# Two attentions in a float32 trunk: a longer lag between the stages of a head, and row sums from a column of ones

## The diff under test

The value buffer gets a 65th column of ones for each head, so that the product gives the row sum beside the 64 output columns; the exponential no longer accumulates it, and VectorE takes the reciprocal out of PSUM and scales both token tiles with one instruction. The transposition of a head moves from one step behind its scores to two, the value product and the division from two to three. ScalarE copies the transposed probabilities before the step's exponential instead of behind it. VectorE makes the low parts of an output chunk one step later and ahead of the step's division.

```diff
--- before.py
+++ after.py
@@ -96,7 +96,7 @@
 SPLIT = 4
 
 
-TURN_LAG, PV_LAG, OUT_LAG, SPREAD_LAG = 1, 2, 2, 4
+TURN_LAG, PV_LAG, OUT_LAG, SPREAD_LAG = 2, 3, 3, 4
 STEPS = HEADS + SPREAD_LAG
 AHEAD = 3
 
@@ -104,6 +104,7 @@
 COMBINES = (6, 7, 8, 9)
 CONSTS = 5 * P + LOG + 4 * HD + 6 * EXPERTS
 ZEROED = 4
+VAL = HD + 1
 
 PICKS_TURN = 3
 
@@ -197,7 +198,7 @@
             return ctx.enter_context(nc.semaphore(name))
 
 
-        raw = sb("raw", [P, RING * UNIT])
+        raw = sb("raw", [P, RING * UNIT + 2 * HEADS])
         w_hi = sb("w_hi", [P, SPLIT, UNIT], F32R)
         w_lo = sb("w_lo", [P, SPLIT, UNIT], F32R)
         x_hi = sb("x_hi", [P, KC, SEQ], F32R)
@@ -223,18 +224,18 @@
         ps = ctx.enter_context(nc.psum_tensor("ps", [P, 8, HALF], F32))
 
 
-        region = raw[:, RING_PRE * UNIT:RING * UNIT]
+        region = raw[:, RING_PRE * UNIT:]
         qT = region[:, 0:2048].rearrange("p (c t) -> p c t", c=KC)
 
 
         kT = region[:, 2048:6144].rearrange("p (o c t) -> p o c t", o=2, c=KC)
-        val = region[:, 6144:8192].rearrange("p (t d) -> p t d", t=T)
-
-
-        qT_high = region[:, 8192:10240].rearrange("p (c t) -> p c t", c=KC)
-        qiT = region[:, 8192:9216].rearrange("p (c t) -> p c t", c=IDX_HEADS // 2)
-        relu = region[:, 9216:9216 + 2 * LOG].rearrange("p (b n) -> p b n", b=2)
-        kiT_low = region[:, 9984:10240]
+        val = region[:, 6144:8224].rearrange("p (t h d) -> p t h d", t=T, h=HEADS)
+
+
+        qT_high = region[:, 8224:10272].rearrange("p (c t) -> p c t", c=KC)
+        qiT = region[:, 8224:9248].rearrange("p (c t) -> p c t", c=IDX_HEADS // 2)
+        relu = region[:, 9248:9248 + 2 * LOG].rearrange("p (b n) -> p b n", b=2)
+        kiT_low = region[:, 10016:10272]
         kiT_high = scratch[:, 2048:2304]
         stage = scratch[:, 0:1024].rearrange("p (t n) -> p t n", t=T)
         turned = scratch[:, 1024:2048].rearrange("p (t n) -> p t n", t=T)
@@ -301,7 +302,7 @@
 
         x_landed, ident_landed, consts_landed, small_landed = (sem(n) for n in (
             "x_landed", "ident_landed", "consts_landed", "small_landed"))
-        zeroed = sem("zeroed")
+        zeroed, sums_ones = sem("zeroed"), sem("sums_ones")
         landed = [sem(f"landed{s}") for s in range(RING)]
         hi_made, lo_made_dve, lo_made_pool, used = sem("hi_made"), sem("lo_made_dve"), sem("lo_made_pool"), sem("used")
         squares, mean_made, std_made, rstd_made, xhat_made = (sem(n) for n in ("squares", "mean_made", "std_made", "rstd_made", "xhat_made"))
@@ -602,7 +603,8 @@
                 if kind == "v":
                     for t in range(T):
                         block_ready(act, b, t)
-                        nc.scalar.activation(val[:, t, c * HALF:(c + 1) * HALF], ps[:, bank_of(b, t), :], ACT.Copy,
+                        nc.scalar.activation(val[:, t, 8 * c:8 * c + 8, 0:HD],
+                                             ps[:, bank_of(b, t), :].rearrange("p (h d) -> p h d", h=8), ACT.Copy,
                                              scale=rstd_of(b, t)).then_inc(evict_act, 1)
                 if kind in ("copy_k", "copy_q"):
                     for t in range(T):
@@ -679,16 +681,6 @@
 
             def attention(k):
                 for n in range(STEPS):
-                    if n < HEADS:
-                        g = k * HEADS + n
-                        act.wait_ge(masked, g + 1)
-                        if n >= 2:
-
-                            act.wait_ge(probs_turned, g - 1)
-                        for t, cols in ((0, slice(0, P)), (1, slice(P, LOG))):
-                            nc.scalar.activation(prob[:, n % 2, cols], logit[:, n % 2, cols], ACT.Exp,
-                                                 bias=neg_max[:, 2 * n + t:2 * n + t + 1],
-                                                 accum_out=row_sum[:, 2 * n + t:2 * n + t + 1]).then_inc(exp_done, 1)
                     m = n - TURN_LAG
                     if 0 <= m < HEADS:
                         g = k * HEADS + m
@@ -697,6 +689,15 @@
 
                             act.wait_ge(pv_done, g - 1)
                         nc.scalar.activation(probT[:, m % 2, :], ps[:, 4 + m % 2, 0:LOG], ACT.Copy).then_inc(probT_made, 1)
+                    if n < HEADS:
+                        g = k * HEADS + n
+                        act.wait_ge(masked, g + 1)
+                        if n >= 2:
+
+                            act.wait_ge(probs_turned, g - 1)
+                        for t, cols in ((0, slice(0, P)), (1, slice(P, LOG))):
+                            nc.scalar.activation(prob[:, n % 2, cols], logit[:, n % 2, cols], ACT.Exp,
+                                                 bias=neg_max[:, 2 * n + t:2 * n + t + 1]).then_inc(exp_done, 1)
                     if n == HEADS:
                         use(units_of(BEFORE_ATTENTION[k])[-1])
                     if spread_round(n) is not None:
@@ -1042,7 +1043,7 @@
                         lo(last + AHEAD)
 
             def attention(k):
-                for n in range(STEPS):
+                for n in range(STEPS + 1):
                     if n < HEADS:
                         g = k * HEADS + n
                         dve.wait_ge(logits_done, g + 1)
@@ -1062,21 +1063,21 @@
                             steps.by(nc.vector.tensor_tensor(full_max[:, two], row_max[:, two], f_tok[:, :, n], ALU.add))
                             dve.wait_ge(max_step, steps.n)
                             nc.vector.tensor_tensor(neg_max[:, two], f_tok[:, :, n], full_max[:, two], ALU.subtract).then_inc(masked, 1)
+                    if spread_round(n - 1) is not None:
+                        spread((SPREAD_A, SPREAD_B)[k], [spread_round(n - 1)])
                     m = n - OUT_LAG
                     if 0 <= m < HEADS:
                         g = k * HEADS + m
                         two = slice(2 * m, 2 * m + 2)
-                        dve.wait_ge(exp_done, 2 * (g + 1))
-                        nc.vector.reciprocal(row_inv[:, two], row_sum[:, two]).then_inc(inv_made, 1)
+                        pv = ps[:, 6 + m % 2, 0:2 * VAL].rearrange("p (t d) -> p t d", t=T)
+                        dve.wait_ge(pv_done, g + 1)
+                        nc.vector.reciprocal(row_inv[:, two], pv[:, :, HD]).then_inc(inv_made, 1)
                         dve.wait_ge(inv_made, g + 1)
-                        dve.wait_ge(pv_done, g + 1)
-                        for t in range(T):
-                            nc.vector.tensor_scalar(xhat[:, t, m * HD:(m + 1) * HD], ps[:, 6 + m % 2, t * HD:(t + 1) * HD],
-                                                    row_inv[:, 2 * m + t:2 * m + t + 1], None, ALU.mult).then_inc(head_out, 1)
+                        nc.vector.tensor_tensor(xhat[:, :, m * HD:(m + 1) * HD], pv[:, :, 0:HD],
+                                                row_inv[:, two].unsqueeze(2).to_broadcast([P, T, HD]),
+                                                ALU.mult).then_inc(head_out, 1)
                     if n == HEADS + 2:
                         lo(units_of(BEFORE_ATTENTION[k])[-1] + AHEAD)
-                    if spread_round(n) is not None:
-                        spread((SPREAD_A, SPREAD_B)[k], [spread_round(n)])
 
             steps = Count(max_step)
             dve.wait_ge(gains_landed, 16)
@@ -1378,6 +1379,8 @@
                     nc.gpsimd.tensor_tensor(a, a, w, ALU.add).then_inc(rope_done, 1)
 
 
+            nc.gpsimd.memset(val[:, :, :, HD:VAL], 1.0).then_inc(sums_ones, 1)
+            pool.wait_ge(sums_ones, 1)
             zeros = (kT[HD:P, 0, :, :], kT[0:HD, 1, :, :], kiT_low[HD:P, :], kiT_high[0:HD, :])
             for i, block_of_zeros in enumerate(zeros):
                 if i:
@@ -1476,7 +1479,7 @@
                     if s == 0 and j == 0:
                         pe.wait_ge(x_landed, 16)
                     elif s in (SPREAD_A, SPREAD_B):
-                        pe.wait_ge(head_out, 2 * (HEADS * (s == SPREAD_B) + 2 * (j + 1)))
+                        pe.wait_ge(head_out, HEADS * (s == SPREAD_B) + 2 * (j + 1))
                     if j >= 2 and spread_bank(s, j) == spread_bank(s, j - 2):
                         pe.wait_ge(spread_lo, KC * s + round_chunks(s) * (j - 1))
                     for c in chunks_of(s, j):
@@ -1619,14 +1622,14 @@
                         g = k * HEADS + m
                         pe.wait_ge(probT_made, g + 1)
                         if m == 0:
+                            pe.wait_ge(sums_ones, 1)
                             pe.wait_ge(*evict_of((B_A, B_KV)[k][-1], T - 1))
                         if m >= 2:
-                            pe.wait_ge(head_out, 2 * (g - 1))
-                        cols = slice(m * HD, (m + 1) * HD)
+                            pe.wait_ge(head_out, g - 1)
                         bank = 6 + m % 2
-                        pe.matmul(ps[:, bank, 0:HD], probT[:, m % 2, 0:P], val[:, 0, cols], start=True, stop=True)
```

(12 more changed lines are left out.)

## The program it belongs to

```python
# mixer_a, for each query t, over the 64 keys that the indexer chose
logits = jnp.einsum('bqhd,bqkhd->bqhk', qb, kg) * scale
probs = jax.nn.softmax(jnp.where(valid, logits, -jnp.inf), axis=-1)
o = jnp.einsum('bqhk,bqkhd->bqhd', probs, vg)
...
# mixer_b, causal, with a bias from the forget gates
logits = jnp.einsum('bqhd,bshd->bhqs', qb, k) * scale
logits = logits + fq.transpose(0, 2, 1)[..., None] - f_keys[:, :, None, :]
probs = jax.nn.softmax(jnp.where(causal, logits, -jnp.inf), axis=-1)
o = jnp.einsum('bhqs,bshd->bqhd', probs, v)
```

## Baseline

| | |
|---|---|
| median of 3 runs | 1271.23 us (1270.99 to 1271.62) |
| the profiled execution | 1271.36 us |
| its span in the profile | 1269.6 us |
| TensorE busy | 1229.6 us, 97% |
| VectorE busy | 952.0 us, 75% |
| ScalarE busy | 844.1 us, 66% |
| GpSimd busy | 234.5 us, 18% |
| granted TensorE clock, mean | 0.994 of full speed |
| first attention in the profile | about 105.6 to 141.6 us |
| second attention in the profile | about 430.2 to 468.4 us |

### Profiler output for the unedited kernel

The page is one execution under the profiler, slowest core; times in us unless marked ns, Lnnn a source line. Parts: engine busy times, 40 slices in busy tenths (PEclk is TensorE's granted clock), DMA queues, the critical chain, the costliest instruction groups (busy, mean ns, idle before and its releaser), DMA issues.

```text
span 1269.6 us, 16301 instructions
## 1 busy us (share of the span) xinstructions
PE 1229.6 (97%) x5838; PEld 1016.4 (80%) x5838; DVE 952.0 (75%) x1092; ACT 844.1 (66%) x917; POOL 234.5 (18%) x117
## 2 busy tenths in 40 slices
PE   6998999999999988999999999999999999999996
PEld 5887788888888777788888888888888888888885
DVE  5696644333453575999989889889889889889896
ACT  5536554443367564777777777777777777777775
POOL 5571236555434310200000000000000000000110
PEclk9999999999999998999999999999999999999999
DMA  7443369655434307899999999999999999999991
GB/s 272 157 166 117 123 236 330 223 184 182 167 133 154 114 1 320 303 424 421 408 396 361 391 395 347 399 391 360 412 378 357 400 399 346 400 376 361 403 374 36
DMA packets 55246, 371.81 MB, mean 293 GB/s; under 512 B 6512, under 2 KB 6784, under 8 KB 12800
## 3 DMA queue, kind: packets, MB, share of 16 engines
q1 hardware_dynamic: 51968, 359.21, 74.0%
q0 software_dynamic: 3168, 11.54, 2.3%
q10 hardware_dynamic: 32, 0.02, 0.0%
HBM read 355.52 MB, written 15.20 MB: 292 GB/s over the span
## 4 chain that ended last, share of the span: by engine, by line
PE 90%; ACT 4%; DVE 3%; issue 2%; DMA 0%; POOL 0%; SPq 0%; ACTq 0%; DVEq 0%
PE ps L1462 28%; PE ps L1464 28%; PE ps L1463 28%; PE ps L1777 2%; DVE scratch L1054 1%; ACT scratch L689 1%; ACT w_hi L534 1%; PE ps L1605 1%; ACT x_hi L567 1%; PE ps L1568 1%; PE ps L1751 0%; PE ps L1615 0%; DMA h<-x 0%; PE ps L1667 0%; DVE w_lo L878 0%
## 5 line engine op out<-in xcount | busy, mean ns | idle before, releaser
L1166 DVE TENSOR_TENSOR w_lo<-raw,w_hi 128x2048 fp32r<-128x2048 f32 x261 | 595.0, 2291 | 70.1 <-ACT w_hi L765 69.7
L765 ACT ACTIVATE w_hi<-raw 128x2048 fp32r<-128x2048 f32 x261 | 498.7, 1918 | 74.1 <-PE ps L1464 73.8
L1462 PE MATMUL ps<-w_hi,x_hi 128*128 128x512 f32 x1152 | 456.9, 397 | 3.8 <-POOL w_lo L1360 2.3
L1464 PE MATMUL ps<-w_hi,x_lo 128*128 128x512 f32 x1152 | 450.1, 391 | 0.0
L1463 PE MATMUL ps<-w_lo,x_hi 128*128 128x512 f32 x1152 | 449.4, 390 | 0.0
L1462 PEld LDWEIGHTS ps<-w_hi,x_hi 128*128 128x128 f32 x1152 | 216.7, 188 | 47.1 <-issue 3.1
L1464 PEld LDWEIGHTS ps<-w_hi,x_lo 128*128 128x128 f32 x1152 | 216.6, 188 | 46.3
L1463 PEld LDWEIGHTS ps<-w_lo,x_hi 128*128 128x128 f32 x1152 | 216.9, 188 | 43.0
L1360 POOL TENSOR_TENSOR w_lo<-raw,w_hi 128x640 fp32r<-128x640 f32 (+2 forms) x70 | 174.7, 2499 | 264.0 <-ACT w_hi L534 263.9
L878 DVE TENSOR_TENSOR w_lo<-raw,w_hi 128x1408 fp32r<-128x1408 f32 (+3 forms) x73 | 137.7, 1895 | 109.5 <-ACT w_hi L534 109.5
L534 ACT ACTIVATE w_hi<-raw 128x2048 fp32r<-128x2048 f32 (+2 forms) x73 | 133.8, 1851 | 61.5 <-PE ps L1464 32.3
(11 more groups left out here) (205 smaller groups left out, 768.0 us busy)
## 6 DMA issues: line engine op xcount, KB each, us to landing
raw<-moe_stream SPq DMA_DIRECT2D x264, 1024.0 KB, 7.7
raw<-pre_stream SPq DMA_DIRECT2D x67, 1024.0 KB, 4.8
xs<-y_sb SPq DMA_DIRECT2D x16, 512.0 KB, 9.0
xhat<-xs POOLq DMA_DIRECT2D x7, 512.0 KB, 11.3
ys<-y_sb POOLq DMA_DIRECT2D x7, 512.0 KB, 9.1
h<-x SPq DMA_DIRECT2D x1, 1024.0 KB, 5.0
out<-xhat SPq DMA_DIRECT2D x4, 256.0 KB, 3.1
cst<-consts SPq DMA_DIRECT2D x1, 600.0 KB, 9.2
```

What stands on the lines that cost most here:

```text
L765: nc.scalar.activation(w_hi[:, (PRE + m) % SPLIT, :], raw_at(s, UNIT), ACT.Copy).then_inc(hi_made, 1)
L1166: nc.vector.tensor_tensor(w_lo[:, i, :], raw_at(s, UNIT), w_hi[:, i, :].bitcast(F32), ALU.subtract).then_inc(lo_made_dve, 1)
L1462: pe.matmul(dst, xh, wh, start=first, stop=False)
L1464: return pe.matmul(dst, xl, wh, start=False, stop=last)
```

## A guess before measuring

TensorE was taken as the last engine ready nearly everywhere. The first attention gains 5.6 us (6.8 less 1.2 charged at its end), the second 6.4: 12.0 us, from 1271.2 to 1259.2 us, range 1255.5 to 1264.0.

## Timing with the edit

New time over old: 0.9934, so faster.

| | before | after |
|---|---|---|
| median | 1271.42 us (1270.99 to 1272.17, 4 runs) | 1262.54 us (1261.04 to 1264.02, 4 runs) |
| the profiled execution, its span | 1271.36 us, 1269.6 us | 1264.02 us, 1262.2 us |
| granted TensorE clock, mean | 0.994 | 0.989 |
| first attention, first scores to the end of the last turning | 36.0 us | 31.2 us |
| second attention, the same | 38.1 us | 31.8 us |

The ratio is 0.9934, 95% interval 0.9922 to 0.9945: faster by 8.9 us. The attentions got 11.2 us shorter, the rest of the kernel 3.9 us longer, which leaves 7.3 of the 7.4 us between the two profiled spans.

A forecast was written before the change was run, and what follows sets the result against it.

The forecast's parts named there:

- The second attention's 6.4 us: Second attention, 38.1 us before: small VectorE steps make its start and steps a little longer; 6.4 us taken as its gain.
- TensorE runs through, at 1.72 us per head: First attention: 1.60 us per head plus 0.23 every second head for turning the output; sixteenth scores 6.8 us earlier.
- That the longer lag does it: Attentions: a two-head lag gives the chain of scores, maximum, exponential and transposition a second step, ending TensorE's 0.63 us wait.
- The column of ones: Attentions: accumulator reads leave ScalarE, one scaling leaves VectorE, both below 1.7 us per head; 65-column matmuls priced at nothing.
- The end of the attention: Attention's end: the next weights' split, 1.90 us on ScalarE, now precedes the last copy of probabilities; 1.2 us charged.
- The matmuls behind only move forward: Matmuls behind the attentions: bound by TensorE, they only start earlier; no loss was charged there.
- The strongest way to be slower: Attentions: VectorE's in-order waits for value products close through TensorE, 0.1 us per head, 32 heads, end 2 us; 1275; slower 0.02.

## Review

### Why the prediction was right, and where it erred

**The total and the direction.** 1259.2 us was forecast, between 1255.5 and 1264.0; 1262.54 us was measured, 8.9 us faster than before where 12.0 were forecast. The main cause: in the first attention a head went from 2.16 us to 1.74 us, the time in which TensorE does a head's work without a wait, for it no longer waits for ScalarE's exponential. In the second one two heads took 4.60 us (from the transposition at 445.38 to the one at 449.98), 2.30 each, and six now take 10.45 us (scores at 440.13 and at 450.58). The two attentions lost 4.8 and 6.4 us, 11.2 of the forecast 12.0. Behind the attentions 3.9 us were given back, and the prediction had nothing of that. The second attention's 6.4 us met the forecast to the tenth, but the prediction took that number without a sum.

**TensorE runs through, at 1.72 us per head.** Right in size. Six heads took 10.44 us in the trace, and there TensorE waits for nobody. From the first scores to the sixteenth it took 23.8 us (105.42 to 129.18), where 23.3 were forecast. The matmuls of 65 columns cost nothing that can be seen: in both chains the three value products of a steady head take 0.17, 0.22 and 0.22 us.

**That the longer lag does it.** Right only together with an order that the prediction passed over. With the lags alone the kernel took 1272.16 us, with the lags and the later low parts 1272.04 us, where the kernel before took 1271.1 and 1271.7 us. With ScalarE's copy ahead of its exponential besides, and nothing else changed, still without the column of ones, it took 1263.69 us. While the copy stood behind the exponential, every second value product waited, through ScalarE's program, for scores that were two heads younger, and the scores after those waited for the product: a round of 4.09 us for two heads, 2.05 us per head, although the lag was already the longer one. What that kernel gained by its 2.05 us it lost at the ends of the attentions and by a lower clock behind the second one. The Trainium skill says in "TensorE: Matmul & The Clock Gate", section "Architectural detail: the array is 16× 32×32, not 1× 128×128", that ScalarE and VectorE take their instructions strictly in order; the trace agrees: in the chain of the kernel with the lags and the later low parts the copy, whose data was there, starts only where 0.68 us of exponential end (122.11 + 0.68 = 122.79 us), while the transpositions that it copies had ended at 121.21 us. Whether the order helps without the lag, or without the later low parts, was not run.

**The column of ones.** The prediction let it take work off engines that do not set the pace once the lag is there. That held: the change without the column gave 8.0 us, and 1263.69 and 1262.54 us are within the intervals of each other. Alone, with the old lags, the column did help, by about 3 us (1268.08 us), for there the exponential was on the path, and in the second attention VectorE's division too; which of the two savings counted was not separated. The two gains do not add up.

**The end of the attention.** The prediction charged 1.2 us in each attention for the split of the next weights, which now stands ahead of the last copy of probabilities on ScalarE. TensorE waits 1.07 us for it in both. Right as a wait, and too small as a price: with the split moved behind the copy the kernel took 1256.96 us, 5.6 us less, where the prediction's two charges make 2.4. The attentions themselves got 3.0 us shorter by it (29.8 and 30.2 us); the rest is the clock behind them.

**"The matmuls behind only move forward".** This step failed. Behind both attentions the projection began with the granted clock at half, for 2.6 us after the first and 5.1 us after the second one; its matmuls stood 0.43 us apart instead of 0.23. The stretch between the attentions grew from 288.6 to 289.9 us, the one behind from 801.2 to 803.8. The cause is the wait just named, with the one of 0.59 us that follows it. When 12 transpositions of the identity, which nobody reads, filled these waits and nothing else changed, the attentions stayed within 0.4 us of their length, the clock stayed at 1.00, the two stretches took 288.6 and 801.9 us and the kernel took 1259.55 us.

**The strongest way to be slower.** It was to be VectorE, waiting for each product before the next maximum. It did not happen: in the steady part VectorE waits for new scores, 1.8 us in 16 us of the first attention, and TensorE for nobody. The terms given for it do not make its total either: 32 heads at 0.1 us and 2 us at the end make about 1276.4 us, not 1275.

### What to carry to other kernels

Here the longer lag between pipeline stages gave slack only once ScalarE's program took the old head before the new one. So look in the chain of waits for an instruction that needs only old data and stands behind one that needs new data, and move it ahead before you lengthen the lag. Put work for the next stage (here a split of 1.9 us) behind the last short copies of this one, not between them. And price a wait of TensorE at the edge of a dense stretch by the clock behind it as well, which here cost more (3.9 us) than the waits themselves (1.07 and 0.59 us in each attention).

### What the runs showed of the hardware

In the changed kernel the granted clock fell to 0.50 of 2.4 GHz at the end of the second attention, where TensorE had waited 1.07 and then 0.59 us; in one window of 3.0 us there it was busy for 1.93:

```profile
453.00:456.00 3.00, 1.93 (x15) 1.45 (x14) 1.25 (x5) 3.00 (x6) 0.25 (x1) 1.00 0.00 0
456.00:459.00 3.00, 2.31 (x10) 1.95 (x11) 2.27 (x4) 0.93 (x4) 1.28 (x1) 0.62 0.00 0
459.00:462.00 3.00, 3.00 (x9) 2.31 (x7) 1.87 (x3) 2.97 (x3) 1.34 (x1) 0.50 0.00 0
```

I had not expected that so short waits are enough. The kernel before had single waits as long (1.42 us at the start of the first attention, 0.98 us in one head of the second), but only one of 0.42 us at the end of each, and the clock stayed at 1.00 through both attentions. With the split moved, one wait of 0.72 us was left at the end, and it stayed there too. With fillers it stayed at 1.00 although the path was as long. The waits alone do not settle it, though: with waits of 0.77 and 0.64 us at the end of the second attention, and 2.18 or 2.19 of 3.6 us busy there, the clock kept 1.00 in the kernel with the lags alone and fell to 0.50 in the one with the later low parts besides. What decided between these two no run here shows. The Trainium skill says in "TensorE: Matmul & The Clock Gate", section "What's actually happening", that the low clock is the default and that activity releases it; the runs with the fillers and with the moved split agree. Nor does the share of busy time in a whole stage tell the clock behind it: the first attention was busier after the change, 29.1 of 31.2 us by its records where it was 30.7 of 36.0, and only its end was worse.
